# Pooling input rows in column tiles: 64 own rows in pairs, the rows ahead of them four side by side

### Which function is being tuned?

```python
u_a, gate_a, u_b, gate_b, m_a, m_b = jnp.split(x @ w_in, cuts, axis=-1)
# pooling: windows of 2, 4, 8, 16 rows, one for each quarter of the channels
diff = mean_of_last_w_rows(u_a) - u_a
y_a  = (diff @ pool_w) * pool_scale * silu(gate_a)
# recurrence over all rows before, by channel
xc = conv4(u_b); r, i = sigmoid(xc @ lru_wa + ba), sigmoid(xc @ lru_wx + bx)
h_t = a_t * h_(t-1) + sqrt(1 - a_t**2) * i_t * xc_t     # a from r
y_b  = h * silu(gate_b)
merged = sigmoid(m_a) * (y_a @ w_proj_a) + sigmoid(m_b) * (y_b @ w_proj_b)
y = layernorm(alpha * x + merged @ w_out)
```

### What was edited?

For the long role only:

- `u_a` of the own 64 rows goes as every other row block does: two slices into two column tiles, 64 stationary columns each. VectorE copies all 128 partitions, both partial sums, to `ua_tok`.
- The rows ahead get a step of their own, `look`, behind the fourth and the eighth block of a panel. It goes over the four blocks again, eight slices, with 32 stationary columns (the 16 rows ahead and 16 own ones, which get weight 0 later), slice k into column tile k mod 4, in the PSUM bank that the next turn doesn't use. A block counts as used at the end of its look. ScalarE copies the 128 x 512 partial sums to `ua_look`.
- `mean` becomes 128 x 8 x 64: the weights of the own rows twice, for the two partial sums, and those of the rows ahead four times, so that the matmul with the means folds the partial sums. Each of its four matmuls becomes two.
- The pool state needs the sum of the two halves of the last own rows: VectorE adds them (32 x 512, a panel) into `bias`, from which they are stored.

```diff
@@ -87,6 +87,7 @@
 OUT_EARLY = 4
 ROW_TICK = 0.06
 SPLIT_AHEAD = 5
+LOOK_EVERY, LOOK_TILES, LOOK_ROWS = 4, 4, 32
 GATES_AT = {(1, 3): 0} | {(n + 1, 1): n for n in range(1, DT - 1)}
 WITH_N = {"small_hi": -3, "small_load": -1, "copy_ub": 0, "conv": 0.12, "conv_split": 0.36, "gate_tanh": 2, "decay_parts": 2, "gated": 2, "less": 3, "root": 3,
           "decay": 4, "drive": 4, "scan": 5, "y_b": 6}
@@ -220,6 +221,8 @@
             _, u, kind, p, h = s
             self.block(("row", kind, p, h))
             self.step(s)
+            if kind == "u_a" and self.r.halves and h % LOOK_EVERY == LOOK_EVERY - 1:
+                self.step(("look", p, h // LOOK_EVERY))
             if self.mixing:
                 self.mixing[0] -= 1
                 if self.mixing[0] == 0:
@@ -243,9 +246,11 @@
                 b = ("u_b", s[1], s[2] * UB_PARTS // UB_TICKS) if s[0] == "u_b" else ("row", *s[2:])
                 first.setdefault(self.at["block", *b], i)
                 last[self.at["block", *b]] = i
-        order = sorted(last, key=lambda j: last[j])
-        self.last_use = {i: j for j, i in last.items()}
-        self.done = {j: k + 1 for k, j in enumerate(order)}
+            elif s[0] == "look":
+                for h in looked_at(s[2]):
+                    last[self.at["block", "row", "u_a", s[1], h]] = i
+        self.last_use = sorted(set(last.values()))
+        self.done = {j: self.last_use.index(i) + 1 for j, i in last.items()}
         self.is_split = [b[0] == "u_b" and not self.r.raw_ub or b[0] == "x" or b[0] == "row" and b[1] in self.r.split_kinds for b in self.blocks]
         split_rows = [j for j, b in enumerate(self.blocks) if b[0] == "row" and self.is_split[j]]
         ub_hi = 0 if self.r.raw_ub else UB_HI
@@ -327,6 +332,11 @@
         self.gates, self.tanhs, self.parts, self.lows = upto(("gate_a", "gate_b")), upto(TANH), upto(("proj_a", "proj_b")), upto(set(ROW_BLOCKS) - {"u_a"})
 
 
+def looked_at(part):
+
+    return range(part * LOOK_EVERY, (part + 1) * LOOK_EVERY)
+
+
 def row_offset(kind, p, h):
 
     first = 0
@@ -367,7 +377,7 @@
 def inputs_of(r):
 
     s = {"x_rows": (P, PW) if r.halves else (r.tok, D),
-         "keep": (P, r.starts), "mean": (r.xo, GROUPS, r.tok)}
+         "keep": (P, r.starts), "mean": (P, 2 * GROUPS, r.tok) if r.halves else (r.xo, GROUPS, r.tok)}
     if not r.older:
         s |= {"x_own": (P, DT, r.xo)}
     else:
@@ -429,7 +439,7 @@
         b["h_init"] = put(nc, ctx, r.name, "h_init", [P, DT, r.samples])
     region("conv_then_r", [("conv_x_lo", [P, r.xe], F32R)], [("r_tanh", [P, r.xe])])
     region("conv_then_i", [("conv_x_hi", [P, r.xe], F32R)], [("i_tanh", [P, r.xe])])
-    pooling = [("ua_tok", [r.xo, PW]), ("diff", [P, PT, r.tok]), ("mean", [r.xo, GROUPS, r.tok]), ("pool_w", [P, GROUPS, 2, 2 * P])]
+    pooling = [("ua_tok", [P if r.halves else r.xo, PW]), ("diff", [P, PT, r.tok]), ("mean", [P, 2 * GROUPS, r.tok] if r.halves else [r.xo, GROUPS, r.tok]), ("pool_w", [P, GROUPS, 2, 2 * P])]
     if r.samples:
         pooling += [("pool_hist", [r.samples * HIST, PW]), ("mean_hist", [r.samples * HIST, GROUPS, r.tok])]
     region("pool_then_gates", pooling, [("tanh_a", [P, D]), ("tanh_b", [P, D])], *([] if r.halves else [[("beta", [P, D]), ("gamma", [P, D])]]))
@@ -439,6 +449,7 @@
             ("stats", [P, PANELS, 6]), ("moments", [P, 2]), ("var", [P, 1]), ("dev", [P, 1]), ("rstd", [P, 1]), ("shift", [P, 1])])
     b["rows"] = b["silu_a"] if r.halves else b["z"]
     if r.halves:
+        b["ua_look"] = b["silu_a"]
         b["gamma"], b["beta"] = b["tanh_a"], b["tanh_b"]
     b["tanh_a"], b["tanh_b"], b["silu_a"] = (b[n][0:r.tok, :] for n in ("tanh_a", "tanh_b", "silu_a"))
     for n in ("gamma", "beta", "z", "moments", "var", "dev", "rstd", "shift"):
@@ -456,7 +467,7 @@
     "mix_done mix_used param_step param_exp params_ready pads_zero "
     "ub_copied conv_hist_in conv_kept conv_step conv_done conv_hi conv_lo gates_done "
     "r_ready i_ready half_ready root_ready gated recur_step h_ready h_kept yb_ready "
-    "row_low row_val gate_tanh gate_used part_step part_ready turn_done turn_taken m_ready "
+    "row_low row_val look_kept last_rows gate_tanh gate_used part_step part_ready turn_done turn_taken m_ready "
     "rest_step out_step z_stats moments_ready var_ready dev_ready shift_ready scaled pool_scaled normed last_normed "
     "y_stored pool_stored rows_stored").split()
 
@@ -644,13 +655,26 @@
                 ins = pe.matmul(out, x_hi, lo, start=False, stop=last and a == 1)
                 continue
             w = raw_block(b, plan, j)[:, cols]
-            if kind == "u_a":
+            if kind == "u_a" and not r.halves:
                 ins = pe.matmul(bank[0:r.xo], b.x_own[:, k, :], w, start=first and a == 0, stop=last and a == 1)
                 continue
-            x = b.x_own[:, k, r.look:] if kind in TANH else {"proj_a": b.ya_s, "proj_b": b.yb_s, "out": b.m_s}[kind][:, k, :]
+            x = b.x_own[:, k, r.look:] if kind in ON_X else {"proj_a": b.ya_s, "proj_b": b.yb_s, "out": b.m_s}[kind][:, k, :]
             out = bank[OWN * a:OWN * (a + 1)] if r.halves else bank[0:tok]
             begin, end = (first, last) if r.halves else (first and a == 0, last and a == 1)
             ins = pe.matmul(out, x, w, start=begin, stop=end)
+        return ins
+
+    def look(p, part):
+
+        if p:
+            pe.wait_ge(s.turn_taken, plan.at["turn", "gate_b", 0] + 1)
+        for h in looked_at(part):
+            w = raw_block(b, plan, plan.at["block", "row", "u_a", p, h])
+            for a in range(2):
+                k = 2 * h + a
+                to = slice(k % LOOK_TILES * LOOK_ROWS, (k % LOOK_TILES + 1) * LOOK_ROWS)
+                ins = pe.matmul(ps[to, BANK_TURN[1 - p], :], b.x_own[:, k, 0:LOOK_ROWS], w[:, a * PANEL:(a + 1) * PANEL],
+                                start=k < LOOK_TILES, stop=k >= DT - LOOK_TILES)
         return ins
 
     def mix(p):
@@ -674,12 +698,17 @@
         if kind == "diff":
 
             pe.wait_ge(s.row_val, plan.at["unit", "u_a", p, 0] + 1)
+            if r.halves:
+                pe.wait_ge(s.look_kept, p + 1)
             pe.wait_ge(s.pool_landed, 32)
             if r.samples:
                 pe.wait_ge(s.states_landed, 16 * 4)
             for a in range(4):
                 i = 4 * p + a
-                ins = pe.matmul(bank[:, a * tok:(a + 1) * tok], b.ua_tok[:, i * P:(i + 1) * P], b.mean[:, i // 2, :], start=True, stop=not r.samples)
+                out, cols = bank[:, a * tok:(a + 1) * tok], slice(i * P, (i + 1) * P)
+                ins = pe.matmul(out, b.ua_tok[:, cols], b.mean[:, i // 2, :], start=True, stop=not r.samples and not r.halves)
+                if r.halves:
+                    ins = pe.matmul(out, b.ua_look[:, cols], b.mean[:, GROUPS + i // 2, :], start=False, stop=True)
                 if r.samples:
                     ins = pe.matmul(bank[:, a * tok:(a + 1) * tok], b.pool_hist[:, i * P:(i + 1) * P], b.mean_hist[:, i // 2, :], start=False, stop=True)
             ins.then_inc(s.turn_done, 1)
@@ -698,7 +727,7 @@
             ins = pe.transpose(bank[:, a * tok:(a + 1) * tok], src[:, a * P:(a + 1) * P], b.ident[:, :])
         ins.then_inc(s.turn_done, 1)
 
-    do = {"u_b": u_b, "gates": gates, "row": row, "mix": mix, "turn": turn}
+    do = {"u_b": u_b, "gates": gates, "row": row, "look": look, "mix": mix, "turn": turn}
     for i, (what, *which) in enumerate(plan.steps):
         ins = do[what](*which)
         if i in plan.last_use:
@@ -779,10 +808,14 @@
         act.activation(b.root[:, :], b.half[:, :], ACT.Sqrt, scale=0.25).then_inc(s.root_ready, 1)
 
     def sum_(u):
-        if not r.halves or plan.units[u][0] in ("u_a", "m_a", "m_b"):
-            return
-        j = plan.at["block", "row", *plan.units[u][:2], row_blocks(plan.units[u][0], plan.units[u][2])[-1]]
+        if not r.halves or plan.units[u][0] in ("m_a", "m_b"):
+            return
+        kind, p, part = plan.units[u]
+        j = plan.at["block", "row", kind, p, row_blocks(kind, part)[-1]]
         act.wait_ge(s.block_used, plan.done[j])
+        if kind == "u_a":
+            act.activation(b.ua_look[:, p * PANEL:(p + 1) * PANEL], ps[:, BANK_TURN[1 - p], :], ACT.Copy).then_inc(s.look_kept, 1)
+            return
         act.wait_ge(s.row_val, u)
         to, of = (slice(OWN, P), slice(0, OWN)) if out_in_upper(*plan.units[u][:2]) else (slice(0, OWN), slice(OWN, P))
         act.activation(b.low[to, :], ps[of, BANK_ROW[u % 2], :], ACT.Copy).then_inc(s.row_low, 1)
@@ -1004,7 +1037,13 @@
         j = plan.at["block", "row", kind, p, row_blocks(kind, part)[-1]]
         if kind == "u_a":
             dve.wait_ge(s.block_used, plan.done[j])
-            dve.tensor_copy(b.ua_tok[:, p * PANEL:(p + 1) * PANEL], ps[0:r.xo, BANK_ROW[u % 2], :]).then_inc(s.row_val, 1)
+            cols = slice(p * PANEL, (p + 1) * PANEL)
+            if r.halves:
```

(14 more changed lines are left out.)

### Where does the old version spend its time?

One profiled execution on the slowest core, in us unless ns is written; L12 is line 12 of the kernel. 1 busy time (PEld: TensorE's weight loads), 2 busy tenths in 40 slices (PEclk: granted clock), 3 DMA queues, 4 the chain that ended last, 5 costly groups with the idle time before them and its releaser, 6 DMA issues.

```text
span 457.7 us, 5097 instructions; the slowest of 8 cores (454.6 to 457.7 us)
## 1 busy us (share of the span) xinstructions
PE 424.0 (93%) x1780; PEld 236.6 (52%) x1780; DVE 250.6 (55%) x369; ACT 182.2 (40%) x244; POOL 34.5 (8%) x68
## 2 busy tenths in 40 slices
PE   6599999999999999999999999999999998699940
PEld 2357365375657566655565656464747383123310
DVE  2537645237373846474757465748373846652434
ACT  4432443342636451535543626363535443421110
POOL 1220101001010101020101010101000000000002
PEclk9889999999999999999999999999999999979995
DMA  7999999995999999989999999999999999999922
GB/s 198 320 340 339 310 349 327 336 312 150 317 288 309 286 318 274 280 278 268 353 341 339 323 323 332 323 335 315 292 335 313 313 326 347 336 323 330 339 88 50
DMA packets 40019, 137.01 MB, mean 299 GB/s; under 512 B 4787, under 2 KB 7075, under 8 KB 39730
## 3 DMA queue, kind: packets, MB, share of 16 engines
q1 hardware_dynamic: 37106, 131.82, 89.4%
q10 hardware_dynamic: 2480, 3.11, 2.2%
q0 software_dynamic: 400, 1.67, 1.5%
HBM read 135.96 MB, written 0.62 MB: 298 GB/s over the span
## 4 chain that ended last, share of the span: by engine, by line
PE 81%; DMA 8%; DVE 4%; SPq 2%; issue 1%; ACT 1%; DVEq 0%; ACTq 0%
PE ps L653 31%; PE ps L594 13%; PE ps L595 12%; PE ps L596 12%; PE ps L648 6%; DMA sb_long_tail_raw<-row_w 4%; DMA sb_all_raw<-ub_w 4%; PE ps L606 2%; PE ps L608 2%; PE ps L607 2%; SPq L539 1%; PE ps L698 1%; SPq L547 1%; DVE sb_long_z L1134 1%; DVE sb_long_z L1133 1%
## 5 line engine op out<-in xcount | busy, mean ns | idle before, releaser
L594 PE MATMUL ps<-sb_long_x_s,sb_long_hi 128*128 128x512 f32 x256 | 104.3, 408 | 7.8 <-DVE sb_long_x_s L872 6.8
L596 PE MATMUL ps<-sb_long_x_s,sb_long_lo 128*128 128x512 f32 x256 | 102.1, 399 | 0.0
L595 PE MATMUL ps<-sb_long_x_s,sb_long_hi 128*128 128x512 f32 x256 | 102.0, 399 | 0.0
L653 PE MATMUL ps<-sb_all_raw,sb_long_x_own 128*64 128x512 f32 x448 | 100.3, 595 | 0.0
L594 PEld LDWEIGHTS ps<-sb_long_x_s,sb_long_hi 128*128 128x128 f32 x256 | 48.6, 190 | 32.9 <-DVE sb_long_x_s L872 9.3
L653 PEld LDWEIGHTS ps<-sb_all_raw,sb_long_x_own 128*64 128x64 f32 x448 | 32.4, 137 | 58.5 <-issue 58.1
L596 PEld LDWEIGHTS ps<-sb_long_x_s,sb_long_lo 128*128 128x128 f32 x256 | 48.6, 190 | 11.8
L595 PEld LDWEIGHTS ps<-sb_long_x_s,sb_long_hi 128*128 128x128 f32 x256 | 48.6, 190 | 11.1 <-issue 0.2
L872 DVE TENSOR_TENSOR sb_long_lo<-sb_all_raw,sb_long_hi 128x1024 fp32r<-128x1024 f32 x32 | 39.1, 1221 | 22.1 <-ACT sb_long_hi L725 22.1
L937 DVE SCALAR_TENSOR_TENSOR sb_long_gx<-sb_long_i_tanh,sb_long_conv_x 128x512 f32<-128x512 f32 x16 | 11.1, 692 | 58.1 <-ACT sb_long_i_tanh L767 58.1
L766 ACT ACTIVATE sb_long_r_tanh<-ps,sb_long_bias_ri 128x512 f32<-128x512 f32 x16 | 11.0, 690 | 70.0 <-PE ps L608 65.3
(11 more groups left out here) (106 smaller groups left out, 427.2 us busy)
## 6 DMA issues: line engine op xcount, KB each, us to landing
sb_all_raw<-row_w SPq DMA_DIRECT2D x190, 512.0 KB, 14.5
sb_all_raw<-ub_w SPq DMA_DIRECT2D x32, 512.0 KB, 14.0
sb_long_tail_raw<-row_w SPq DMA_DIRECT2D x18, 512.0 KB, 15.7
sb_all_raw<-long_x SPq DMA_DIRECT2D x8, 512.0 KB, 10.8
sb_long_small_raw<-lru_w ACTq DMA_DIRECT2D x15, 128.0 KB, 6.8
sb_long_pool_w<-pool_w ACTq DMA_DIRECT2D x1, 1024.0 KB, 14.0
sb_long_bias<-b_merge SPq DMA_DIRECT2D x8, 128.0 KB, 11.9
sb_long_tanh_a<-ln_g POOLq DMA_DIRECT2D x1, 512.0 KB, 9.0
```

Source lines behind the costliest of these rows:

```text
L594: pe.matmul(out, hi, b.x_s[:, k, 0:r.u], start=k == 0, stop=False)
L595: pe.matmul(out, hi, b.x_s[:, k, r.u:], start=False, stop=False)
L596: ins = pe.matmul(out, lo, b.x_s[:, k, 0:r.u], start=False, stop=k == DT - 1)
L653: ins = pe.matmul(out, x, w, start=begin, stop=end)
```

### How long did it take before?

| | us |
|---|---|
| median of 3 runs | 459.67 (458.98 to 463.19) |
| the profiled execution | 459.61 |
| its slowest span (core 5, long) | 457.7 |
| TensorE busy on core 5 | 424.0 (93%) |
| VectorE, ScalarE busy | 250.6, 182.2 |
| mean rate of loads on core 5 | 299 GB/s |

### What was expected?

TensorE was taken to bound long cores in the changed stretch: 3.66 - 0.4 = 3.3 us saved, ending them at 454.4. The short core then sets the time: 454.9 + 1.9 = 456.8 us, range 456.0 to 458.2.

### Faster or slower?

New time over old: 0.9962, so close to no change.

The kernel after takes 457.62 us (median of 20 runs; 459.62 for 20 runs of the kernel before beside them). The ratio is 0.9962, 95% interval 0.9946 to 0.9977: 2.0 us less, 1.7 us by the ratio. Forecast were 456.8 us and no change by more than 1%.

The account below looks back on a forecast made before the run.

Parts of the forecast that it names:

- Own rows in pairs, looks as quads: Long cores' u_a on TensorE: own rows 13.95 us and rows ahead 6.98, in place of 27.62.
- Two at a time: Rival: quads on TensorE bring nothing over pairs; long cores end at 461.0, time 462.9 us; chance 0.12.
- Changes of shape: Eight more changes of tile shape in the long cores' two u_a bursts on TensorE cost 1.3 us.
- Means: Diff turns on TensorE get 8 more matmuls, 16 records, costing 1.73 us in full on the path.
- TensorE's account: TensorE on a long core: 27.62 - 13.95 - 6.98 - 1.3 - 1.73 = 3.66 us saved.
- ScalarE and VectorE at nothing: Two added PSUM copies (0.597 us each) and two additions (0.68 each) on long cores cost nothing.
- The first weight block: Tile 2's first weight block, delayed by 176 KB more of means, costs long cores 0.4 us (0 to 0.6).
- over 1 us was named as a sign of being wrong: Sign against the forecast: TensorE waiting over 1 us for tile 2's first weight block after a burst.
- The saving of a long core reaches its end: Load gates move with TensorE, so the whole 3.3 us comes off a long core: 457.7 to 454.4.
- The rival in which it goes nowhere: Rival: the last loads set the end and come as before, time 459.6 us; chance 0.09.
- Nothing of the short core is touched: Core 7's unchanged program still ends at 454.9 us, becomes slowest, and hides the saving beyond 2.8 us.
- the short core gains too: Rival: short core gains from shifted loads, long ones save 4.5 us or more; time 455.1 or less; chance 0.06.

Follow-up runs that it names:

- e6: Kernel after with the look in two column tiles instead of four: 492.70 us, no ratio given.
- e12: Kernel after with one look of sixteen slices per panel instead of two of eight: 459.04 us, ratio 0.9991 to the kernel before.
- e9: Kernel after, unchanged, measured a third time: 458.11 us, ratio 0.9969 to the kernel before.
- e5: Kernel after, unchanged, measured again: 458.07 us, ratio 0.9966 to the kernel before.
- e3: Kernel after with half of the short core's output projection matmuls left out: 460.58 us, ratio 0.9927 to the kernel before.
- e2: Kernel before with half of the short core's output projection matmuls left out: 463.68 us, ratio 0.9999 to the kernel before.
- e4: Kernel after without the rows ahead (no looks, their copies or their matmuls with the means): 467.24 us, ratio 1.0057 to the kernel before.
- e11: Kernel after, long cores' loads of blocks 59 to 96 waiting for six more used blocks: 459.53 us, ratio 1.0001 to the kernel before.
- e8: Kernel after with 12 instead of 16 row buffers on the long cores: 464.77 us, ratio 1.0100 to the kernel before.

### Why was the prediction right, and where not?

The forecast of 456.8 us stands 0.8 from the median of 457.62, inside its own range. Step by step:

**Own rows in pairs, looks as quads: right.** Rows at 0.218 us a record, looks 1.85 for a forecast of 1.74 plus a share of the shape changes. Two at a time, some 3.5 us a look, is refuted by the 1.85, and e6 shows what two tiles do take (3.56). The Trainium skill, in "TensorE: Matmul & The Clock Gate", Part 3, has matmuls start and end strictly in program order. As the prediction read it, with both records of a matmul as steps of their own, that would have made a look of 16 records 3.4 us, 0.43 for each of its eight matmuls; the measured 1.85 disagrees with that reading.

**Changes of shape: over-sized.** 1.3 us was taken. u_a cost 27.62 us before; the two bursts became 3.30 and 2.57 shorter, so it costs 21.75 now, which is 13.95 + 6.98 + 0.82: 0.10 us a change, and 0.15 by e12.

**Means: near.** 1.73 more was forecast, 3.52 - 1.73 = 1.79 came. TensorE's account is then 3.30 + 2.57 - 1.79 = 4.1 us for a forecast of 3.66.

**ScalarE and VectorE at nothing: nothing in the runs speaks against it.** No wait of TensorE for the look's copy or for the addition is among the waits of any long core. It wasn't tried by itself.

**The first weight block: the wrong size.** Forecast 0.4 us on every long core, at most 0.6, worked out from core 5 and a later load; over 1 us was named as a sign of being wrong. Measured: 0 on core 5 and up to 1.63 on others (up to 2.24 on core 4 in e9); over the seven cores (1.63 + 0.20 + 1.24 + 0.91) / 7 = 0.6. On core 0 the block was not later (split by 58.14, before 58.30), so the 176 KB more cost nothing there; TensorE was through with the burst 5.0 us earlier (56.57 for 61.58, where it ends in the kernel before), 3.30 by the shorter burst and 1.7 by one that began earlier in this execution. The step left out that cores begin the burst up to 4 us apart (45.4 to 49.6 in the profile after). 4.1 - 0.6 = 3.5, and the slowest long core gained 3.3 us in e5, 3.0 in e3 against e2, 2.4 in e9.

**The saving of a long core reaches its end: right.** e2 and e3 show it, and the tail moved. The rival in which it goes nowhere falls.

**Nothing of the short core is touched: the step that failed.** Its program isn't, but its loads are. It was put at 454.9 and came to 455.6 (456.0 and 454.9 in the other sets, 2.4 and 1.3 us more than in the kernel before beside them). That core 7 ends later when the long cores load more, and earlier when they load less, is shown by e4 (7 us later) and e6 (4 us earlier than e5) in opposite directions, and its rate follows in e11 and e12. That the same is behind the 1.3 to 2.4 us of the change itself is inferred from its windows. Which of the long cores take it from core 7, and how much arises in 93 to 139 us, stays open. The rival "the short core gains too" had the coupling, with the wrong sign. That the forecast landed within a microsecond owes something to a starting point: 454.9 was one execution, and the medians of before were 453.6 on one chip and 458.5 on the other. From 453.6 the same steps would have put the long cores last, at 454.4, and the time at 456.3.

### What carries over to other kernels?

When cores run unlike programs from one memory, a core whose code isn't touched is still touched: ask what the others' faster pace does to the rate of its loads, above all if its DMA share is 1.00 and its engines wait load by load. Work out how much of a saving is left when the slowest core changes, and give that next core a range of its own, from many runs rather than one profile. A wait at a seam is to be read on every core, since it depends on when each arrives.

### What was not expected of the hardware?

Column tiles of 32 run four side by side with 32-bit matmuls: 0.116 us for a record of 128x512, for 0.222 in two tiles and 0.43 untiled. Matmuls that take 128 and 64 partitions in turn cost 0.36 us per two records instead of 0.22, at a granted clock of 1.00 in both (e6). At a DMA share of 1.00 a core moved between 309 and 354 GB/s in one stretch (e4, e11), less when the other cores loaded more, though not by a fixed rule (310 in e3, 336 in e8): a full share says that the queues are busy, not what they bring.
